# Early x, split constants, x copied ahead, and statistics two units behind in a two-layer decoder trunk

**Profiler page.** How to read it: one execution, slowest core, us unless ns; L and a number is a source line. 1 busy time by engine, 2 the same in 40 slices (tenths; PEclk the granted TensorE clock), 3 DMA queues, 4 the chain that set the end, 5 groups by cost and what they waited for, 6 DMA issues and landing times.

```text
span 2572.1 us, 43275 instructions; the slowest of 8 cores (2564.2 to 2572.1 us)
## 1 busy us (share of the span) xinstructions
PE 2386.9 (93%) x15887; PEld 1410.1 (55%) x15888; DVE 902.4 (35%) x1729; ACT 1047.2 (41%) x1984; POOL 246.8 (10%) x471
## 2 busy tenths in 40 slices
PE   1999999999999799999999999988999999999997
PEld 0655555565667454556555555645455565555564
DVE  1155520225530216451033543022554305265412
ACT  2543541454252354353264344235435416442521
POOL 1111011011111010001010000000000100100000
PEclk9999999999999899999999999999999999999999
DMA  9888665879777894257465366566444744744652
GB/s 177 127 135 132 90 103 89 138 119 158 125 112 116 175 149 71 50 87 127 76 102 95 67 99 99 85 141 123 78 85 83 116 82 84 120 83 81 101 80 77
DMA packets 77451, 272.30 MB, mean 106 GB/s; under 512 B 9344, under 2 KB 11648, under 8 KB 77056
## 3 DMA queue, kind: packets, MB, share of 16 engines
q0 software_dynamic: 67248, 244.38, 59.0%
q1 hardware_dynamic: 10000, 25.14, 3.4%
HBM read 504.12 MB, written 13.65 MB: 201 GB/s over the span
## 4 chain that ended last, share of the span: by engine, by line
PE 80%; DVE 6%; issue 5%; DMA 5%; ACT 4%; SPq 0%; DVEq 0%; POOL 0%; ACTq 0%; POOLq 0%
PE pall L533 80%; DMA bigB<-bias 1%; DMA xA<-xin 1%; DVE bigB L972 1%; DVE regB L972 1%; DVE bigA L972 1%; DMA wslot<-w_ff 1%; DVE rD L972 1%; ACT sqB L854 1%; ACT regB L917 1%; DVE tmp L972 1%; DMA xB<-xin 1%; DMA wslot<-w_ada 1%; DVE regA L972 0%; ACT pall L889 0%
## 5 line engine op out<-in xcount | busy, mean ns | idle before, releaser
L533 PE MATMUL pall<-regB,wslot 128*128 128x384 bf16 x3888 | 669.9, 326 | 21.4 <-DVE rD L972 11.7
L533 PE MATMUL pall<-regA,wslot 128*128 128x384 bf16 (+4 forms) x3887 | 642.0, 319 | 15.3 <-ACT regA L917 7.0
L533 PEld LDWEIGHTS pall<-regB,wslot 128*128 128x128 bf16 x3888 | 375.4, 98 | 279.0 <-issue 40.3
L533 PEld LDWEIGHTS pall<-regA,wslot 128*128 128x128 bf16 x3888 | 372.4, 98 | 245.4 <-issue 38.8
L533 PE MATMUL pall<-bigB,wslot 128*128 128x384 bf16 (+1 forms) x2752 | 468.3, 325 | 3.0 <-DVE bigB L972 3.0
L533 PE MATMUL pall<-bigA,wslot 128*128 128x384 bf16 (+1 forms) x2688 | 439.1, 318 | 8.6 <-DMA wslot<-w_ff 5.4
L533 PEld LDWEIGHTS pall<-bigB,wslot 128*128 128x128 bf16 (+1 forms) x2752 | 263.8, 98 | 176.9 <-issue 11.5
L533 PEld LDWEIGHTS pall<-bigA,wslot 128*128 128x128 bf16 x2688 | 261.9, 98 | 162.3 <-issue 14.6
L854 ACT ACTIVATE sqA<-pall 128x384 bf16<-128x384 f32 (+1 forms) x96 | 45.3, 472 | 394.2 <-PE pall L533 394.1
L1273 POOL DMA_DIRECT2D wslot<-w_ff x192 | 101.3, 529 | 921.6 <-PE pall L533 921.6
L841 ACT ACTIVATE bigB<-pall 128x384 bf16<-128x384 f32 x192 | 94.1, 490 | 153.9 <-PE pall L533 153.9
(11 more groups left out here) (117 smaller groups left out, 1747.8 us busy)
## 6 DMA issues: line engine op xcount, KB each, us to landing
wslot<-w_ff POOLq DMA_DIRECT2D x192, 512.0 KB, 7.3
wslot<-w_in POOLq DMA_DIRECT2D x150, 512.0 KB, 9.1
wslot<-w_ada POOLq DMA_DIRECT2D x48, 512.0 KB, 10.2
wslot<-w_brc POOLq DMA_DIRECT2D x24, 512.0 KB, 6.8
wslot<-w_bra POOLq DMA_DIRECT2D x24, 512.0 KB, 7.0
wslot<-w_o POOLq DMA_DIRECT2D x24, 512.0 KB, 7.4
xA<-xin SPq DMA_DIRECT2D x12, 384.0 KB, 15.6
xB<-xin SPq DMA_DIRECT2D x12, 384.0 KB, 7.1
```

Source lines behind the costliest of these rows:

```text
L533: return e.matmul(out, lhsT=lhsT, rhs=rhs, start=start, stop=stop, **kw)
```

**Starting point.**

| | before |
|---|---|
| median of 3 runs | 2573.25 us (2569.17 to 2593.01) |
| profiled execution | 2573.6 us, span of its slowest core 2572.1 us |
| spans of the eight cores | 2564.2 to 2572.1 us |
| TensorE clock granted, mean | 0.990 to 0.994 of full |
| PE (TensorE products) busy | 2386.9 us, 93% |
| ACT (ScalarE) busy | 1047.2 us, 41% |
| DVE (VectorE) busy | 902.4 us, 35% |
| moved by DMA | 272.30 MB, mean 106 GB/s |

**Computes.**

```python
def trunk_layer(x, c, conv_prefix, attn_fn, ...):          # two layers, all 1024 wide, D_FF 4096
    mod = einsum('bd,de->be', silu(c), w_ada) + b_ada
    sh1, sc1, ga1, sh2, sc2, ga2 = split(mod, 6)
    h = rms_norm(x, g_pre1) * (1 + sc1) + sh1
    b_g, c_g, xc, q, k, v, gates = split(h @ w_in, SPLITS)
    conv_out, conv_tail = short_conv(c_g * xc, conv_prefix, conv_w)      # depthwise, width 3
    y_conv = (b_g * conv_out) @ w_br_conv
    attn_out, k_tail, v_tail = attn_fn(q, k, v, rel_table, sinks)        # window 128, 16 heads, 2 KV heads, sinks
    y_attn = attn_out @ w_br_attn
    g_conv, g_attn = split(sigmoid(gates), 2)
    mixed = (g_conv * y_conv + g_attn * y_attn) @ w_o
    x = x + ga1 * rms_norm(mixed, g_post1)
    h2 = rms_norm(x, g_pre2) * (1 + sc2) + sh2
    ff = square(relu(h2 @ w_ff1)) @ w_ff2
    x = x + ga2 * rms_norm(ff, g_post2)
    return x, conv_tail, k_tail, v_tail
# run for x_prompt (4, 4096, 1024) and, with the same weights, x_sample (128, 8, 1024);
# softmax = exp(scores + bias) / (sum of exp + exp(sink)); outputs: both x, and the last
# rows of u = c_g*xc, k and v of each layer
```

**Modification.**

- Start: SyncE loads c, then the first quarter of tile 0's x, the 128 tokens ahead of it, the small constants and the rest of x. GpSimd issues no weights until that x has landed. Tile 1's x and the bias table are issued once the product `("ada", 0, 3)` is done. SiLU of c waits for c alone; the exponentials of sinks and bias move to a step `tables` behind tile 1's first gates, and the bias is staged in another part of `bigB`. Each slice of the scale and shift has a signal of its own, and the w_ada slices are taken in pairs among the first `xr` and `hh` steps.
- Next group: when a tile's last W_ff2 product in layer 1 is done, the x of the tile two further on is loaded to the room of `mixed1` (the upper half of `big`), and squares and normalisation for layer 0 read it there. The sum x + f stays in `xT` and y is stored from it; the new x is loaded a second time, to `xT`, at gate unit 8, behind that store.
- Attention: `dd` of the block before (on VectorE: sum of exponentials plus sink) stands ahead of `pr` part 0 (exponentials times bias factor) of the present block.
- `with_ssq`: the sum of squares of a unit stands behind the second matmul unit after it, counting matmul units alone; before, it stood behind the next step of any kind.

```diff
--- before.py
+++ after.py
@@ -163,13 +163,16 @@
         u = [[] for _ in range(8 if cur else 4)]
         if cur:
             u[0] += [("sc",) + cur + (0,)]
+            if prv:
+                u[1] += [("dd",) + prv]
             u[1] += [("pr",) + cur + (0,)]
             u[2] += [("sc",) + cur + (1,)]
             u[3] += [("pr",) + cur + (1,)]
             u[4] += [("sc",) + cur + (2,)]
             u[5] += [("pr",) + cur + (2,)]
         if prv:
-            u[1 if cur else 0] += [("dd",) + prv]
+            if not cur:
+                u[0] += [("dd",) + prv]
             u[2 if cur else 1] += [("rd",) + prv]
             u[4 if cur else 3] += [("oo",) + prv]
         f += u
@@ -188,12 +191,14 @@
     out, due = [], []
     for u in units:
         out.append(u)
-        out += due
-        due = []
-        if u[0] == "wo" or (u[0] == "ff2" and u[4] == 3):
-            if u[3] < 7:
-                due = [("ssq", which, u[1], u[2], u[3])]
-    return out + due
+        if u[0] not in DENSE:
+            continue
+        out += due[:1] if len(due) == 2 else []
+        due = due[-1:]
+        last = u[0] == "wo" or (u[0] == "ff2" and u[4] == 3)
+        due.append(("ssq", which, u[1], u[2], u[3]) if last and u[3] < 7 else None)
+        out = [x for x in out if x]
+    return out + [x for x in due if x]
 
 
 def alternate(a, b, n):
@@ -210,9 +215,9 @@
         if c:
             S += [("ssq", "pre1", 0, 0, c - 1)]
     S += [("ssq", "pre1", 0, 0, 7), ("rstd", "pre1", 0, 0)]
-    S += [("ada", 0, s) for s in (4, 5, 6, 7, 0, 1, 2, 3)]
     for i in range(5):
         if i < 4:
+            S += [("ada", 0, 4 + i), ("ada", 0, i)]
             S += [("xr", "pre1", 0, 0, 2 * i), ("xr", "pre1", 0, 0, 2 * i + 1)]
         if i:
             S += [("hh", "pre1", 0, 0, 2 * i - 2), ("hh", "pre1", 0, 0, 2 * i - 1)]
@@ -241,6 +246,8 @@
             S += seg
             S += weave(kvq(B) + gates(B, 0), [[("diag", g, l, i)] for i in range(4)], [3, 6, 9, 12])
             S += [("save", g, l)]
+            if (g, l) == (0, 0):
+                S += [("tables",)]
             mods = (later if l == 0 else later1) if g == 0 else []
             S += weave(alternate(gates(A, 1), gates(B, 1), 2), mods[:4], range(3, 4 * len(mods[:4]), 4))
             convA = [[("conv", A, l, m)] for m in range(8)]
@@ -477,7 +484,7 @@
     ustl = sb("ustl", [128, NCH, 32], F32)
     kout, vout, scst = rD[:, 0:256], rD[:, 256:512], rD[:, 512:768]
     cstage = expS[:, 0, 0:136]
-    bstage = big[1][:].rearrange("p c t -> p (c t)")[:, 0:4096].bitcast(F32)
+    bstage = big[1][:].rearrange("p c t -> p (c t)")[:, 8 * TW:8 * TW + 4096].bitcast(F32)
     pall = es.enter_context(nc.psum_tensor("pall", [128, 4096], F32))
 
     def bank(i):
@@ -491,7 +498,9 @@
     v_evac, v_u, v_norm, v_hb, v_prob, v_rd, v_mlp, v_set, v_kv = (signal(n) for n in ("v_evac", "v_u", "v_norm", "v_hb", "v_prob", "v_rd", "v_mlp", "v_set", "v_kv"))
     w_here = [signal("w_here%d" % i, 16) for i in range(NW)]
     x_here = [[signal("x_here%d_%d" % (i, j), 16) for j in range(4)] for i in range(2)]
+    x_ahead = [[signal("x_ahead%d_%d" % (i, j), 16) for j in range(4)] for i in range(2)]
     xh_here = signal("xh_here", 16)
+    bias_here, cin_here = signal("bias_here", 16), signal("cin_here", 16)
     c_here, id_here, sc_here = signal("c_here", 16), signal("id_here", 16), signal("sc_here", 16)
     y_out = [signal("y_out%d" % i, 16) for i in range(2)]
     kv_out, cv_out, cache_out = signal("kv_out", 16), signal("cv_out", 16), signal("cache_out", 16)
@@ -510,6 +519,10 @@
     def sq_view(key, lo):
         g = Geo(key[1], key[2])
         return sqb[g.S][:, plan.sq[key] % NSQ, g.off + lo:g.W]
+
+    def x_of(which, t, l):
+
+        return mixed1[t % 2] if which == "pre1" and l == 0 and t >= 2 else xT[t % 2]
 
     def lo_of(which, t, l):
         g = Geo(t, l)
@@ -824,6 +837,8 @@
             elif kind == "q":
                 a_evac.done(copy(big[g.S][:, 24 + s[3], g.lo:TW], mid, scale=0.125), (s,))
             elif kind == "gate":
+                if (t, l, s[3]) == (1, 0, 8):
+                    act.wait_ge(a_set, "E")
                 a_evac.done(e.activation(out=big[g.S][:, s[3], g.lo:TW], in_=mid, func=AF.Sigmoid), (s,))
             elif kind == "cg":
                 m = s[3]
@@ -852,9 +867,7 @@
             if prior:
                 act.wait_ge(ps_full, ("ssq",) + prior)
             a_sq.done(e.activation(out=sq_view(key, g.lo), in_=bank(b)[:, g.off + g.lo:g.W], func=AF.Square), key)
-            if kind == "ff2" and l == 0 and t >= 2:
-                act.wait_ge(y_out[g.S], t - 2)
-            act.wait_ge(v_set, "der", l, kg)
+            act.wait_ge(v_set, "der", l, kg, m // 2)
             a_evac.done(e.activation(out=dst[g.S][:, m, g.lo:g.P], in_=bank(b)[:, g.off + g.lo:g.off + g.P], func=AF.Identity,
                                      scale=der[:, l, kg, m, 0:1]), (s[:4],))
 
@@ -867,7 +880,7 @@
                 act.wait_ge(ps_full, ("ssq",) + prior)
             lo = lo_of(which, t, l)
             if which == "pre1" and l == 0:
-                act.wait_ge(x_here[g.S][c // 2], t)
+                act.wait_ge((x_ahead if t >= 2 else x_here)[g.S][c // 2], t)
             elif which == "pre1":
                 act.wait_ge(v_norm, "x", "post2", t, 0, c // 2)
             else:
@@ -877,7 +890,7 @@
                 a_sq.done(e.activation(out=sqb[0][:, plan.sq[key] % NSQ, 0:128], in_=xh[:, c, :], func=AF.Square))
                 a_sq.done(e.activation(out=sq_view(key, 0), in_=xT[0][:, c, :], func=AF.Square), key)
             else:
-                a_sq.done(e.activation(out=sq_view(key, lo), in_=xT[g.S][:, c, lo:TW], func=AF.Square), key)
+                a_sq.done(e.activation(out=sq_view(key, lo), in_=x_of(which, t, l)[:, c, lo:TW], func=AF.Square), key)
 
         def rms(s):
             _, which, t, l = s
@@ -905,15 +918,13 @@
             ka, kb = (0, 1) if which == "pre1" else (3, 4)
             lo = lo_of(which, t, l)
             act.wait_ge(v_norm, "xr", which, t, l, c)
-            act.wait_ge(v_set, "der", l, ka)
-            act.wait_ge(v_set, "der", l, kb)
+            act.wait_ge(v_set, "der", l, ka, c // 2)
+            act.wait_ge(v_set, "der", l, kb, c // 2)
             prev = before(t, l)
             if which == "pre2":
                 act.wait_ge(ps_full, ("bg", t, l, 7))
             elif prev:
                 act.wait_ge(v_norm, "x", "post2", *prev, 3)
-                if l == 0:
-                    act.wait_ge(y_out[g.S], t - 2)
             a_hb.done(e.activation(out=hb[g.S][:, c, g.off + lo:g.off + g.P], in_=tmp[:, tmp_of[s[1:]], g.off + lo:g.off + g.P], func=AF.Identity,
                                    scale=der[:, l, ka, c, 0:1], bias=der[:, l, kb, c, 0:1]), s[1:])
 
@@ -935,9 +946,12 @@
         for s in steps:
             kind = s[0]
             if kind == "start":
+                act.wait_ge(cin_here, "c")
+                a_set.done(e.activation(out=scT[:].rearrange("p c n -> p (c n)"), in_=cstage, func=AF.Silu), ("scT",))
+            elif kind == "tables":
                 act.wait_ge(c_here, "all")
-                a_set.done(e.activation(out=scT[:].rearrange("p c n -> p (c n)"), in_=cstage, func=AF.Silu), ("scT",))
                 a_set.done(e.activation(out=es_t[:], in_=es_t[:], func=AF.Exp), ("es",))
+                act.wait_ge(bias_here, "bias")
                 a_set.done(e.activation(out=E[:].rearrange("p a h i -> p (a h i)"), in_=bstage, func=AF.Exp), ("E",))
             elif kind in ("k", "v", "q", "gate", "cg", "bg", "ff1"):
                 evac(s)
@@ -993,7 +1007,7 @@
             dst = der[:, l, k, m0:m0 + 2, :]
             dve.wait_ge(ps_full, s)
             dve.wait_ge(c_here, "all")
-            names = [("der", l, k)] if sl % 4 == 3 else []
+            names = [("der", l, k, sl % 4)]
             if gofs is None:
                 v_set.done(tt(dst, pv, bb, ALU.add), (s,), *names)
                 return
@@ -1011,10 +1025,6 @@
             g = Geo(t, l)
             dve.wait_ge(ps_full, s)
             dve.wait_ge(a_evac, ("cg", t, l, m))
-            if m == 0 and t >= 2 and l == 0:
-                dve.wait_ge(y_out[g.S], t - 2)
-            if g.S == 0 and m == 0 and t >= 2 and l == 0:
-                dve.wait_ge(y_out[1], t - 1)
             pv, cg = bank(plan.bank[s]), tmp[:, cg_no[s[1:]] % 2, :]
             if not g.last:
                 v_evac.done(tt(u_p[g.S][:, m, 2 + g.lo_u:2 + TW], pv[:, g.off + g.lo_u:g.W], cg[:, g.off + g.lo_u:g.W], ALU.mult), (s,))
@@ -1048,8 +1058,6 @@
             if g.g > 0:
                 prev = before(t, l)
                 dve.wait_ge(v_u, "u", t - 1, l, 7)
-                if l == 0:
-                    dve.wait_ge(y_out[0], t - 2)
                 dve.wait_ge(v_norm, "x", "post2", *prev, 3)
                 v_u.done(cp(u_p[0][:, :, 0:2], ucar[:, l]), ("head", t, l))
 
@@ -1139,12 +1147,13 @@
             dve.wait_ge(a_evac, (kind, t, l, c + 1))
```

(54 more changed lines are left out.)

**Estimate beforehand.** TensorE, 93% busy, was taken as the bound, so only its idle and slow-clock time could be won. Terms 12 + 28 + 9 + 30 = 79 us off 2573 gave 2494 us, range 2464 to 2526.

**Effect.** Change in run time: -3.4%.

| | before | after |
|---|---|---|
| median of 4 runs | 2583.13 us (2569.17 to 2695.52) | 2490.62 us (2488.97 to 2908.95) |
| ratio of the undisturbed runs | | 0.9657, 95% interval 0.9597 to 0.9716 |
| profiled execution | 2573.6 us, span 2572.1 | 2491.24 us, span 2489.6 |
| TensorE clock granted, mean by core | 0.990 to 0.994 | 0.992 to 0.995 |
| PE busy | 2386.9 us, 93% | 2379.4 us, 96% |

Products are now at line 546, VectorE's tensor-tensor operations at 986, the square of a W_o or MLP output at 869, the squares of x at 891 (tile 0) and 893.

A forecast was written before the change was run, and what follows sets the result against it.

The forecast's parts named there:

- What bounds the kernel: Whole kernel: TensorE, 93% busy, is the bound, so only its idle time and the slow-clock time behind it can be won.
- Sums of squares: Tile B's post units: squares come 0.7 us late for their sums, 32.6 us in all; two matmul groups behind, 28 us go.
- Denominators: Attention: adding them ahead of the product, about 1.1 us sooner, frees the bank earlier; half of 18.3 us goes, 9 us.
- Next x: Where the next group begins: 16 us of A's waits, about 5 of B's, 9 of clock; together 30 us.
- 7 and 5 us lost: Around both next-group places: clock at 0.80 over 35 us and 0.87 over 40 us; 9 us expected back.
- Start: Tile 0's first nine w_in slices end at 82 us instead of 94, then bound by DMA; 12 us won.
- The 94: Start of the kernel before: time in us at which TensorE was taken to end tile 0's first nine w_in slices.
- The way to slower: Held-back weights starve TensorE 30 us at the start, second x loads delay later weights; about 2600 us; chance of slower 0.02.

**Why the prediction was right, and which terms were off.**

**The main cause.** The kernel was faster (ratio 0.9657, interval 0.9597 to 0.9716; 2490.6 us where 2494 were forecast, in the forecast range of 2464 to 2526) because four separate sources of idle time of TensorE were cut, each by its own part of the change: TensorE sat idle for 185.2 us before and for 110.2 after, with the same products. With each part put alone on the kernel before, the median fell from 2574.2 us by

| part alone | forecast | measured, medians | interval, from the ratio |
|---|---|---|---|
| sums of squares behind real matmul units | 28 us | 32.3 us | 27 to 38 |
| next x copied ahead | 30 us | 27.9 us | 23 to 33 |
| denominators summed first | 9 us | 19.9 us | 15 to 25 |
| start | 12 us | 10.3 us | -7 to 18 |
| sum | 79 us | 90.4 us | |

The whole change won 82.5 us between the two profiled spans. The parts' sum is 8 us above that, within their intervals, so the parts hardly overlap; whether these 8 us are overlap or noise stays open. The largest of the four is the sums of squares. That the total came within 4 us of the forecast is in part luck: put alone, the denominators brought 11 us more than forecast and the sums of squares 4, and what the other two parts brought less (2 us each) and these 8 us took most of it back.

**What bounds the kernel: right.** The prediction said that only TensorE's idle time and the slow-clock time behind it can be won. TensorE was idle for 2572.1 - 2386.9 = 185.2 us before and 2489.6 - 2379.4 = 110.2 us after: 75.0 us from idle time and 7.5 us from busy time, which the same products took less, are the 82.5 us.

**Sums of squares: right in cause, 4 us low.** Two tiles, A and B, take turns. The prediction said that in tile B a step without a matrix product stood between a square on ScalarE and its sum on TensorE. TensorE's 48 waits for these squares, 32.6 us, fell to one of 0.7, and with this part alone the kernel took 2541.9 us against 2574.2. With the sum one unit behind in place of two, but still counting matmul units alone, the waits were 2.4 us and the time 2491.2 us against 2490.6. So what counts is that a unit of 1.3 us of products stands between, and the second unit of the change is not what won.

**Denominators: the step that failed.** The prediction said that adding up the denominators ahead of VectorE's product, about 1.1 us sooner, would take away half of the 18.3 us that TensorE waits for them. With this part alone all but 0.9 us went, and the kernel took 2554.3 us against 2574.2, 19.9 less: each wait was at most 1.4 us, and the sum moved ahead of a VectorE product of 1.23 us, in the instance looked at also of a masking of 0.49 us, which covers it. The rows at hand allowed this: 20 waits of 0.9 us on average, less than the prediction's own 1.1 us. Halving them was a caution that nothing in the profile asked for. The 2.5 us above the 17.4 of these waits are not traced to one cause. The fear that the product made later would hold something up did not come true: with this part alone no other wait of TensorE grew by more than 2 us.

**Next x: the sum right, its parts not.** The prediction summed 16 us of waits for squares of tile A's new x, 5 us for those of tile B's, and 9 us of clock. 18 us came from A (20.4 to 2.5 us). From B none came in the whole change: its waits away from the start are 14.1 us, against 13.5. B's copy is issued when B's last MLP product is done, 845.0 us in the first instance, and lands some 18 us later (median of the four quarters), at a time when DMA is busy throughout (share 1.04 from 845 to 860 us) with y, x and weights:

```profile
bigA<-xin SPq DMA_DIRECT2D x4, 384.0 KB, 6.5
bigB<-xin SPq DMA_DIRECT2D x4, 384.0 KB, 18.1
```

These are issues of the changed kernel from 820 to 880 us; the last number is the median time in us from issue to landing. A's copy is issued at 821.9 us and lands in 6.5, and TensorE, at work on B's products, comes to its first sum at 831.1. B's copy is not there when TensorE comes to its sums at 857 us, which then wait 4.6 us at once. That the other traffic delays it is read from these rows; no run took that traffic away. The clock gave 7.5 us where 9 were forecast (7.2 with this part alone). The prediction's 7 and 5 us lost take in idle time, in which a slow clock costs nothing; an estimate by TensorE's busy time in the two stretches is 24.59 x 0.20 = 4.9 and 27.31 x 0.13 = 3.6 us. That is about what came back: of the two stretches with 0.80 and 0.87 before, the first is at 1.00 and the second at 0.99 after, but in the 40 to 45 us behind them, where B's x is waited for, the clock is 0.92 and 0.93 where it was 0.92 and 0.91.

**Start: right in cause, a few us high.** TensorE's first product comes at 9.6 us in place of 48.9, and tile 0's first pass, its products with the first nine slices of w_in, ends at 85.0 us in place of 91.8: 7 us are kept of 39 (medians of the eight cores: 84.0 and 91.7; 82.3 with the start alone, which took 2564.0 us against 2574.2). The prediction put the two ends at 82 and 94, for 12 us. The interval of this part reaches below zero because one of its five executions took 2586.1 us; the other four, 2562.0 to 2565.8, are all less than the lowest of before, 2572.6. The 94 is a misreading: its row shows TensorE busy until 94 us, but the pass is over at 91.8 and tile 1's has begun. The rest is lost to DMA, as it said: until that pass is over the same bytes must come in either order (14.5 MB in the first 92 us before, 14.7 after). DMA share and GB/s (the last two numbers) in the changed kernel:

```profile
20.00:45.00 25.00, 4.64 (x128) 4.08 (x128) 7.04 (x27) 4.66 (x6) 3.71 (x7) 1.00 1.03 160
45.00:60.00 15.00, 10.08 (x60) 5.83 (x61) 1.61 (x5) 5.89 (x11) 0.53 (x1) 1.00 1.04 204
...
65.00:70.00 5.00, 2.88 (x17) 1.51 (x17) 0.00 (x0) 1.69 (x4) 0.00 (x0) 0.99 1.05 260
```

All 16 DMA engines are busy while TensorE works in short pieces. That x comes ahead of the weights is not what won: with the weights let go at once and all else as changed, the kernel took 2488.1 us, 2.5 less, and the pass ended at 82.5 us on the profiled core (median of eight 82.6). With the hold the DMA share in the first 20 us is 0.62, without it 0.89. Which of the other steps of the start (SiLU that no longer waits for the bias table, tile 1's x and the bias issued late) brings the 7 us was not tried apart.

**The way to slower.** The prediction feared that weights held back behind x starve TensorE for 30 us at the start. TensorE did wait 24.1 us there for slices of w_ada, but these waits stand where one of 48.9 us for tile 0's squares stood, and all waits of the first 130 us together are 43.8 us in place of 53.8. It feared too that the second loads of x hold back weights in the later groups; this did not show: the waits for MLP weights were 5.4 us before and 6.6 after, with 6.3 MB more moved. The "50 us won elsewhere" of that rival are 67 by the prediction's own terms (28 + 9 + 30).

**What to carry to other kernels.**

Where TensorE is busy for over 90% of the time, go through its list of waits and price each row by itself: here four causes, each with its own small reordering, made 3.4%, and to within 8 us they added up. Set beside each wait how much sooner the new order brings the step it waits for; where that is more than the wait, expect all of it. A lag between a producer and the product that reads it must be counted in steps in which TensorE really works; a step of another engine's in the same list gives no time. Where DMA is busy throughout, as at the start here, a load that is moved earlier pays little unless the bytes needed until the next full stretch of work become fewer, so count them before the order is changed, and for an early copy ask what else DMA does at that moment.

**What the hardware showed that was not expected.**

After short pieces of work TensorE's clock can fall even where the kernel has already begun its dense part, and it does so on some cores and not on others. In the changed kernel TensorE works in pieces from 55 to 69 us, between waits for tile 1's x, and then without a gap. Below are two cores of the same execution, core 1 and core 2, each with these 14 us and with the five us from 70 to 75 (busy us and products of TensorE come first, the granted clock is the third number from the end):

```profile
55.00:69.00 14.00, 8.65 (x46) 4.27 (x46) 0.00 (x0) 6.32 (x14) 0.00 (x0) 1.00 1.03 227
70.00:75.00 5.00, 5.00 (x32) 3.00 (x31) 0.57 (x2) 2.30 (x5) 0.00 (x0) 1.00 1.06 213
```

```profile
55.00:69.00 14.00, 8.64 (x46) 4.27 (x46) 0.00 (x0) 6.53 (x15) 0.00 (x0) 1.00 1.03 226
70.00:75.00 5.00, 5.00 (x23) 2.61 (x22) 0.00 (x0) 1.25 (x3) 0.00 (x0) 0.70 1.04 224
```

With the same 46 products behind them, one core then did 32 products at 1.00 and the other 23 at 0.70, which between the levels of 1.2 and 2.4 GHz means about 60% of the five us at 1.2 GHz. On the profiled core the clock was 0.67 there. The first 88 dense products took 14.46 us on two of the eight cores and 15.5 to 16.1 on six, so the fall costs up to 1.7 us at this place.

The Trainium skill, page "TensorE: Matmul & The Clock Gate", section "Part 1: The HAM clock gate (the "warmup" mystery)", says that the gate goes by how busy the array has been of late, with an idle state at 1.2 GHz and a busy state at 2.4 GHz. That the clock falls behind work in pieces and comes back in dense work agrees with it (0.70 in the row above, 1.00 on core 2 from 75 to 80 us); why core 1 kept its clock after the same amount of work stays open. So idle time ahead of a dense stretch can cost twice, once as idle time and once as slow products: of the 82.5 us of the whole change, 7.5 are products that took less time.
